# Seven block products for both token halves of the up-projection, the shared product seeded into other PSUM banks

### What is the reference?

```python
def _conv_ffn(x, w_up, conv_w, w_down):
    g, u = jnp.split(x @ w_up, 2, axis=-1)                   # (B, S, D_FF) each
    return (jax.nn.silu(_causal_dwconv(g, conv_w)) * u) @ w_down
...
    for i in range(DEPTH):
        ...
        h = _rmsnorm(x, f_norm[i])
        x = x + _conv_ffn(h, f_w_up[i], f_conv[i], f_w_down[i])
    return _rmsnorm(x, final_norm)
```

### What does the change do?

Blocks 3 to 10 take seven products for both halves of the tokens, so the two plain units of those blocks (64 matmuls) become a second quad (56). The second half gets token sums of its own (`XT`), made during block 2 and block 3, and the buffers of the down-projection's weight sums move. The first product is shared by two results: before, ScalarE copied it to SBUF and VectorE added the sixth pair of products (A12) to it there; now ScalarE copies it into two further PSUM banks (`gc`, `uc`), and TensorE sums A12 onto it in place. The banks come from a table, since successive quads hand them on in another order. The weight sums, hidden sums and differences move to other places in VectorE's order. The DMA scratch size is halved. The diff, cut to its core:

```diff
 
+BOTH = range(3, NBLK)
...
+        for r, hh in ((1, 0), (0, 0)) + (((1, 1), (0, 1)) if blk in BOTH else ((0, 1), (1, 1))):
             j = 2 * blk + r
...
+def bank_table(layer):
+
+    quads, units, downs = {}, {}, {}
+    for e in range(8):
+        units[e] = early_banks(layer, e)
+    order = units[6][0] + units[6][1] + units[7][0] + units[7][1]
+    for t in range(3):
+        for blk in BLOCKS[t]:
+            if blk > 2 and blk - 1 in BOTH and blk not in (4, 8):
+                ga, ua, gb, ub, gc, uc, x, y = order
+            else:
+                ga, gc, ua, uc, gb, ub, x, y = order
+            quads[blk, 0] = (ga, ua, gb, ub, gc, uc, x, y)
+            if blk in BOTH:
+                quads[blk, 1] = (x, y, gb, ub, gc, ga, ua, uc)
+                ga, ua, gb, ub, gc, uc, x, y = quads[blk, 1]
+                order = (x, y, gb, ub, gc, ga, ua, uc)
+                down = (x, y, gb, ub, gc, ga, uc, ua)
+            else:
+                units[4 * blk + 2] = tuple(sorted((x, y))), tuple(sorted((gb, ub)))
+                units[4 * blk + 3] = tuple(sorted((gc, ga))), tuple(sorted((ua, uc)))
+                order = down = sum((units[e][w] for e in (4 * blk + 2, 4 * blk + 3) for w in range(2)), ())
+        downs[t] = order = down
+    return quads, units, downs
...
+        self.WT1 = sb("wt1", [128, 4, 512], BF16)
+        self.WT2 = self.G[1][:, 0:1024].bitcast(BF16).rearrange("p (k c) -> p k c", c=512)
+        in_s = self.S[:].rearrange("p h v -> p (h v)").bitcast(BF16).rearrange("p (k c) -> p k c", c=512)
+        in_sb = both[:].rearrange("p i w -> p (i w)").rearrange("p (k c) -> p k c", c=512)
+        in_gb = self.GB[0][:].bitcast(BF16).rearrange("p (k t) -> p k t", t=512)
+        self.XT = [(self.XT1, self.XT2, self.XT4), (in_s, in_sb, in_gb)]
 
         self.CX1 = self.XT1
...
+    def unheld(self, layer, blk):
+
+        if blk in (4, 8):
+            return self.v_add, PBASE[(PH_F0, PH_F1)[layer] + blk // 4]
+        return self.v_h, 44 * layer + 4 * blk
 
...
+                    self.pe_quad(layer, blk, 0)
+                    if blk in BOTH:
+                        self.pe_quad(layer, blk, 1)
+                    else:
+                        self.pe_unit(layer, 4 * blk + 2)
+                        self.pe_unit(layer, 4 * blk + 3)
                 if t < SEVEN:
...
+            if hh:
+                pe.wait_ge(*(self.unheld(layer, blk) if n < 2 else (self.v_quad, 4 * (q - 1) + n - 1)))
...
         for gu in range(2):
-            pe.wait_ge(self.v_quad, 6 * q + 1 + gu)
-            product((gb, ub)[gu], gu, A12, lambda k: XN[:, 4 + k, FIRST], True)
-        pe.wait_ge(self.v_wup, 2 * q + 2)
+            product((gc, uc)[gu], gu, A12, lambda k: XN[:, 4 + k, FIRST], False)
+        pe.wait_ge(self.v_wup, 2 * m + 2)
         for gu in range(2):
-            pe.wait_ge(self.v_quad, 6 * q + 3 + gu)
+            pe.wait_ge(self.v_quad, 4 * q + 3 + gu)
             product((ga, ua)[gu], gu, S4, lambda k: XN[:, 4 + k, SECOND], False)
...
+    def pe_after_up(self, layer, t, k):
+
+        pe = self.pe
+        blk = BLOCKS[t][-1]
+        last = 44 * layer + 4 * blk + 4
+        if blk in BOTH:
+            q = quad_no(layer, blk, 1)
+            if k < 2:
+                pe.wait_ge(*self.unheld(layer, blk))
+            elif k < 4:
+                pe.wait_ge(self.v_quad, 4 * q + k - 1)
+            elif k < 6:
+                pe.wait_ge(self.a_quad, 8 * q + 3 + k)
+            else:
+                pe.wait_ge(self.v_h, last)
+        elif k // 2 % 2:
+            pe.wait_ge(self.v_h, last - 2 + k // 4 + 1)
+        else:
+            pe.wait_ge(self.a_gc, plain(layer, 4 * blk + 2 + k // 4) + 1)
...
                 elif r == 2:
@@ -1306,9 +1374,12 @@
             for e in range(2 if layer == 0 else 0, 8):
                 self.act_unit(layer, e)
             for blk in range(2, NBLK):
...
+        seeded(1)
+        copied(1, PS[:, gc, :], ga, 1.0)
+        seeded(2)
+        copied(2, PS[:, uc, :], ua, 1.0)
+        act.wait_ge(self.v_t0, 44 * layer + second - 1)
         copied(3, G2[:, 514:1026], gb, -1.0)
+        after_plain = hh == 0 and blk - 1 not in BOTH and blk not in (4, 8)
+        if not after_plain and (hh or leads_quad(second - 1)):
+            self.act_silu(layer, second - 1)
+        if blk > 2:
+            pblk, phh = QUADS[QUADS.index((blk, hh)) - 1]
+            act.wait_ge(self.v_h, 44 * layer + 4 * pblk + 2 * phh + 1)
         copied(4, self.U22, ub, -1.0)
+        if after_plain:
+            self.act_silu(layer, second - 1)
         copied(5, G2[:, 2:514], ga, -1.0)
         copied(6, self.U21, ua, -1.0)
-        act.wait_ge(self.v_h, 44 * layer + 4 * blk)
-        last_tap(second, 3)
+        act.wait_ge(self.v_quad, 4 * q + 3)
+        last_tap(second)
+        act.wait_ge(self.v_t0, 44 * layer + first - 1)
+        copied(11, G1[:, 2:514], gc, 1.0)
         copied(13, G1[:, 514:1026], ga, 1.0)
-        act.wait_ge(self.a_quad, 7 * q + 7)
-        last_tap(first, 5)
+        act.wait_ge(self.a_quad, 8 * q + 8)
+        last_tap(first)
         self.act_silu(layer, second)
-        self.act_silu(layer, first)
+        if hh and not leads_quad(first) or blk not in BOTH:
+            self.act_silu(layer, first)
 
...
-            self.norm_sum(layer, u - 4)
+            self.norm_sum(layer, 0, u - 4)
+        elif u == 10:
+            self.norm_sum(layer, 1, 0)
+            self.norm_sum(layer, 1, 1)
+        elif u == 11:
+            self.norm_sum(layer, 1, 3)
         self.dve_taps(layer, u, 1)
         self.dve_taps(layer, u, 0)
         if 5 <= u < 8:
             self.hidden_diff(layer, 0, u - 5)
-        elif u >= 8 and u % 4 == 2 and final:
-            self.weight_sum(layer, t, 0)
-        elif u % 4 == 3 and final:
-            self.weight_sum(layer, t, 2)
-        elif u >= 8 and u % 4 == 3 and blk + 1 < NBLK:
-            self.up_weight_sum(layer, blk + 1, 0)
         if u == 7:
             self.up_weight_sum(layer, 2, 0)
+        elif u == 11:
+            self.up_weight_sum(layer, 3, 0)
...
+        final = hh and blk in (3, 7)
+
+        if blk == 2:
+            self.hidden_diff(layer, 0, 3)
+        elif blk == 3 and hh == 0:
+            self.norm_sum(layer, 1, 2)
+        elif hh == 0 and blk not in (4, 8):
+            self.up_weight_sum(layer, blk, 1)
+        if hh == 1 and t == 1 and within in (1, 2):
+            self.hidden_diff(layer, 1, 2 * within - 2)
+            self.hidden_diff(layer, 1, 2 * within - 1)
+        elif hh == 0 and blk == 7:
+            self.hidden_sum(layer, 1, 0)
+            self.hidden_sum(layer, 1, 1)
+        elif final:
+            self.weight_sum(layer, t, 0)
+        if hh == 0:
+            self.zero_halo(second)
+            self.zero_halo(first)
 
...
-        arrived(11, 6)
-        vector.tensor_tensor(G1[:, 2:514], G1[:, 2:514], PS[:, gb, :], ALU.add).then_inc(self.v_quad, 1)
-        arrived(12, 6)
-        vector.tensor_tensor(self.U11, self.U11, PS[:, ub, :], ALU.add).then_inc(self.v_quad, 1)
         self.dve_taps(layer, second, 1)
         self.dve_taps(layer, second, 0)
+        if blk == 3 and hh == 0:
+            self.hidden_sum(layer, 0, 0)
+            self.hidden_sum(layer, 0, 1)
+        elif final:
+            self.weight_sum(layer, t, 2)
+        elif hh == 1 and blk + 1 < NBLK:
+            self.up_weight_sum(layer, blk + 1, 0)
         self.dve_taps(layer, first, 1)
         self.dve_taps(layer, first, 0)
         dve.wait_ge(self.a_silu, 44 * layer + second + 1)
-        dve.wait_ge(self.v_quad, 6 * q + 6)
-        vector.tensor_tensor(self.H[:, H2, 0:512], A2[:, 0:512], self.U21, ALU.mult)
-        vector.tensor_tensor(self.H[:, H2, 512:1024], A2[:, 512:1024], self.U22, ALU.mult).then_inc(self.v_h, 1)
+        dve.wait_ge(self.v_quad, 4 * q + 4)
+        vector.tensor_tensor(self.H[:, H2, lo], A2[:, 0:512], self.U21, ALU.mult)
+        vector.tensor_tensor(self.H[:, H2, hi], A2[:, 512:1024], self.U22, ALU.mult).then_inc(self.v_h, 1)
         dve.wait_ge(self.a_silu, 44 * layer + first + 1)
         dve.wait_ge(self.p_quad, 14 * q + 14)
-        vector.tensor_tensor(self.H[:, H1, 0:512], A1[:, 0:512], self.U11, ALU.mult)
-        vector.tensor_tensor(self.H[:, H1, 512:1024], A1[:, 512:1024], PS[:, ua, :], ALU.mult).then_inc(self.v_h, 1)
+        vector.tensor_tensor(self.H[:, H1, lo], A1[:, 0:512], PS[:, uc, :], ALU.mult)
+        vector.tensor_tensor(self.H[:, H1, hi], A1[:, 512:1024], PS[:, ua, :], ALU.mult).then_inc(self.v_h, 1)
+        if final:
+            self.weight_sum(layer, t, 1)
...
```

More of the change, by code:

```diff
@@ L80 @@
 UNITS = unit_table()
+UNIT_OF = {(j, hh): e for e, (j, hh, _, _, _) in enumerate(UNITS)}
 UBASE = [0, 16, 32, 44]
@@ L86, with quad_no @@
 A11, A12, A21, A22, S3, S1, S2, S4 = range(8)
-PLAIN = 26
+PLAINS = [e for e in range(44) if e < 8 or e % 4 >= 2 and e // 4 not in BOTH]
+QUADS = [(blk, hh) for blk in range(2, NBLK) for hh in range(2) if hh == 0 or blk in BOTH]
 def plain(layer, e):
```

(142 more changed lines are left out.)

124 lines of the change are left out of this document (54 added, 70 removed).

### What does the profiler show before the change?

One profiled execution on the slowest core, in us unless ns is written; L12 is line 12 of the kernel. 1 busy time (PEld: TensorE's weight loads), 2 busy tenths in 40 slices (PEclk: granted clock), 3 DMA queues, 4 the chain that ended last, 5 costly groups with the idle time before them and its releaser, 6 DMA issues.

```text
span 1365.7 us, 20450 instructions; the slowest of 8 cores (1362.8 to 1365.7 us)
## 1 busy us (share of the span) xinstructions
PE 1337.8 (98%) x6386; PEld 602.2 (44%) x6386; DVE 1056.6 (77%) x1426; ACT 643.8 (47%) x1139; POOL 209.8 (15%) x319
## 2 busy tenths in 40 slices
PE   7999999999999999999999999999999999999997
PEld 3444444444444444444444444444444444444443
DVE  5766666668899788977798777775889788897778
ACT  5756775644530555035564333355452155503556
POOL 6223211211200121111100001001011012101200
PEclk9999999999999999999999999999999999999999
DMA  9984423926661765436576444356274276534625
GB/s 215 195 196 97 86 55 66 133 57 86 87 84 16 91 80 77 63 49 75 71 117 91 47 47 63 49 99 101 30 95 64 35 87 78 77 48 63 82 55 218
DMA packets 139643, 116.99 MB, mean 86 GB/s; under 512 B 85009, under 2 KB 118033, under 8 KB 139538
## 3 DMA queue, kind: packets, MB, share of 16 engines
q0 software_dynamic: 53552, 76.79, 41.7%
q1 hardware_dynamic: 85984, 38.90, 12.9%
q10 hardware_dynamic: 2, 0.00, 0.0%
HBM read 155.74 MB, written 8.39 MB: 120 GB/s over the span
## 4 chain that ended last, share of the span: by engine, by line
PE 83%; DVE 7%; issue 4%; ACT 4%; DMA 1%; POOL 1%; DVEq 0%; ACTq 0%; SPq 0%; POOLq 0%
PE PS L1022 19%; PE PS L1039 15%; PE PS L1153 13%; PE PS L876 7%; PE PS L1101 6%; PE PS L1182 4%; PE PS L1229 4%; PE PS L1201 4%; PE PS L931 3%; PE PS L1248 3%; PE PS L793 3%; DVE ffn_ga L2066 2%; DVE ffn_ga L2070 2%; ACT ffn_ga L1552 1%; DMA wring<-a_w_in 1%
## 5 line engine op out<-in xcount | busy, mean ns | idle before, releaser
L1022 PE MATMUL PS<-xn,wring 128*128 128x512 bf16 x1664 | 362.7, 379 | 0.0
L1022 PEld LDWEIGHTS PS<-xn,wring 128*128 128x128 bf16 x1664 | 162.7, 98 | 196.3 <-issue 0.2
L1552 ACT ACTIVATE ffn_ga<-ffn_ga 128x1024 f32<-128x1024 f32 x88 | 93.0, 1057 | 150.4 <-DVE ffn_ga L2070 150.4
L1567 ACT ACTIVATE ffn_ga<-PS 128x512 f32<-128x512 f32 x72 | 42.8, 595 | 226.4 <-PE PS L1039 226.4
L1785 DVE TENSOR_TENSOR X<-X,PS 128x512 f32<-128x512 f32 x224 | 139.4, 679 | 6.7 <-PE PS L1153 6.4
L1039 PE MATMUL PS<-xn,wring 128*128 128x512 bf16 x576 | 130.2, 379 | 0.0
L1153 PE MATMUL PS<-wring,hh 128*128 128x512 bf16 x512 | 113.1, 379 | 1.8 <-DVE hh L2110 1.8
L1729 DVE TENSOR_TENSOR X<-X,PS 128x512 f32<-128x512 f32 x128 | 83.5, 680 | 25.4 <-PE PS L931 17.3
L2110 DVE TENSOR_TENSOR hh<-ffn_ga,PS 128x1024 bf16<-128x1024 f32 x52 | 63.5, 1221 | 49.4 <-ACT ffn_ga L1552 49.3
L1340 ACT ACTIVATE xtm<-X 128x1024 bf16<-128x1024 f32 x68 | 71.9, 1057 | 57.3 <-DVE X L1729 47.4
L1039 PEld LDWEIGHTS PS<-xn,wring 128*128 128x128 bf16 x576 | 56.4, 98 | 67.9
(11 more groups left out here) (200 smaller groups left out, 2084.4 us busy)
## 6 DMA issues: line engine op xcount, KB each, us to landing
wring<-f_w_up POOLq DMA_DIRECT2D x80, 256.0 KB, 10.2
wring<-f_w_up POOLq DMA_DIRECT2D x40, 512.0 KB, 9.3
wring<-f_w_down POOLq DMA_DIRECT2D x44, 256.0 KB, 9.2
X<-x SPq DMA_DIRECT2D x16, 512.0 KB, 5.4
out<-X SPq DMA_DIRECT2D x16, 512.0 KB, 2.6
wring<-b_w_in POOLq DMA_DIRECT2D x12, 512.0 KB, 12.3
X<-x POOLq DMA_DIRECT2D x8, 512.0 KB, 15.6
wring<-a_w_in POOLq DMA_DIRECT2D x8, 256.0 KB, 14.0
```

The source lines that it names most:

```text
L1022: ins = mm(self.PS[:, b0 + t, :], w[:, gu, 2 * jb + kc // 4, kc % 4 * 128:(kc % 4 + 1) * 128], self.XN[:, kc, c:c + 512], start=(kc == 0), ...
L1552: self.nc.scalar.activation(A[:], A[:], AF.Silu).then_inc(self.a_silu, 1)
```

### What were the times without the change?

| | us |
|---|---|
| time, median of 3 runs | 1368.9 |
| profiled execution, time | 1366.97 |
| its span, slowest core | 1365.7 |
| PE (TensorE matmul) busy | 1337.8 (98%) |
| DVE (VectorE) busy | 1056.6 (77%) |
| ACT (ScalarE) busy | 643.8 (47%) |
| POOL (GpSimd) busy | 209.8 (15%) |

### What happened to the run time?

The kernel now needs 0.96% more time.

The changed kernel takes 1382.7 us (median of four runs) where the kernel before takes 1368.9: ratio 1.0096, 95% interval 1.0079 to 1.0114. It is slower by about one per cent. One of the four runs of each kernel was slow (1537.5 us after, where the granted clock of one die was 0.86 to 0.88, and 1523.4 before) and counts in the medians but not in the ratio; the other three after the change took 1380.2, 1380.7 and 1384.7 us.

A forecast was written before the change was run, and what follows sets the result against it. The prediction took TensorE to bound the kernel where the change acts. It summed 1368.9 - 27.7 saved + 8 of block stalls + 12 at the down-projections to about 1361 us, and predicted 1360 us, range 1345 to 1374.

The forecast's parts named there:

- 20 us of stalls: TensorE's priced waits: 8 us for VectorE in blocks 3, 5, 6 and 7 of two layers, 12 us at four down-projections.
- The saving: Up-projection, TensorE: 8 matmuls fewer in each of 8 blocks in 2 layers, 128 at 0.217 us, at most 27.7 us.
- VectorE left without slack: Seven-product blocks: about 11.2 us a half, with memsets and two weight sums about 24.2 us a block, against TensorE's 24.3.
- the idle time behind ScalarE's copy: Each seven-product half: VectorE's taps wait for ScalarE's scaled copy and halo copy, so some 0.7 us of idle returns.
- Stalls of 1 us: Blocks 3, 5, 6 and 7, which also carry hidden or token sums: 1 us each, 8 us in two layers.
- The slower way that the prediction named: VectorE can't follow: all 32 halves lose about 1 us beyond the 20 counted, about 1390 us; over 2% slower: chance 0.04.
- 3 us more at each of four down-projections: Wait for hidden rows behind the last half's long VectorE chain, with two weight sums of 1.22 us: 12 us in all.

### Why was the prediction wrong?

The forecast was 1360 us, a small gain; measured were 1382.7 us, ratio 1.0096 to the kernel before, outside the range of 1345 to 1374. The direction was missed because the costs were priced too low: the sum had 20 us of stalls, and TensorE lost 35.3 us more than before, with 2.8 us behind it that the sum left out. The saving and the place of the cost, VectorE's chain, were right.

- **The saving, 27.7 us.** Right: 128 matmuls fewer at 0.216 us. With VectorE's side sums (sums of weights, tokens and hidden rows) cut to a sixteenth of their columns, the changed kernel took 1352.5 us beside 1368.05 before, so 15.5 us of the saving reach the time there.
- **VectorE left without slack, about 24.2 us a block against 24.3 of TensorE.** Right: one half took VectorE 11.2 us from first add to last multiply, as forecast, the idle time behind ScalarE's copy came back at 0.83 us (forecast 0.7), and a half with two differences of hidden rows took 12.3 us on both engines.
- **Stalls of 1 us in each of blocks 3, 5, 6 and 7, 8 us in two layers.** This step failed: TensorE's loss in blocks 3 to 10 rose by 19.7 us. Block 3 alone lost 10.2 us in two layers, where 2 was priced, and before 0.2. The four token sums that its second half needs (7.0 us of VectorE a layer) were put into blocks 2 and 3; they held up the weight sum that block 3's third pair of products waits for, and TensorE waited 2.6 us. The prediction counted VectorE's work per block and did not look at which product waits for which sum. With these token sums cut to a sixteenth of their columns, block 3 lost 3.2 us and the ratio to the kernel before was 1.0034. Block 7 lost 4.4 us, where 2 was priced, and the halves of the remaining blocks at most 0.9 each. The slower way that the prediction named, about 1 us more in every one of the 32 halves, is not what happened either: 22 of them lost about 0.5 us or less, and the loss gathered where sums stand.
- **3 us more at each of four down-projections, 12 us.** Mis-sized: 15.5 us. The wait for hidden rows was 2.7 us longest (10.8 in all, before 1.8), so 9.0 us more of waits, less than priced. But TensorE's granted clock fell to its lower level for 3.4 us behind the wait, which costs 1.7 us each time, 6.8 us on a core with all four; the sum had no term for it. With the down-projection's weight sums cut to a sixteenth of their columns, the wait was 1.6 us, the clock stayed up and the four stages lost 6.8 us in place of 17.8. That the 12 us came so near to 15.5 is partly luck, as the clock made up for waits that were shorter.
- **No term for what follows.** The convolution stage between the two feed-forwards grew by 1.3 us and the end by 1.5. VectorE's last multiply of layer 0's up-projection ended 5.2 us after the first matmul of the last down-projection before, and 7.1 us after the change; it adds the projection's results later, and the first product of the convolution stage waits 1.1 us for such an add, where before it didn't wait. With the side sums cut, the 7.1 us stayed and so did the growth (1.5 us each), so it isn't the sums'. That the lag makes the 2.8 us is read from the traces and wasn't tried.

The main cause of the loss is shown: VectorE's side sums, put into a chain of adds, taps and multiplies that has no slack once both halves take seven products. Cut to a sixteenth of their columns they give back 27 of the 39 us that TensorE lost in the changed kernel, and 28 us of time. In the kernel before, where each block kept a plain half, nearly the same cut gave 4.8 us. The strongest rival, the latency of the chain itself and the one buffer that ScalarE's fourth copy of each half waits for, holds the smaller part: 12 us stay lost without the sums, and doubling the buffer, with all sums kept, took 1.5 us off TensorE's loss. How much of the change would be left if the sums were made elsewhere at full size wasn't tried.

The Trainium skill, page "TensorE: Matmul & The Clock Gate", section "Part 1: The HAM clock gate", says that TensorE's clock has two levels, 1.2 and 2.4 GHz, and that idling takes it to the lower one. The trace agrees: behind a wait of 2.70 us weight loads stood 0.42 us apart, and 0.216 us elsewhere.

### What carries over to other kernels?

Before matmuls are taken away at the price of side work, lay the side engine's chain of one period beside TensorE's new period: when they come out equal, TensorE pays for sums put into it, and most where a product waits for the sum or for what stands behind it. Here 54.7 us of VectorE's sums cost TensorE 27.0 us, where with slack 42.6 us had cost 3.4. Price each sum by the product or stage that waits for it, not by the engine's mean load; VectorE's busy share was only 79% here, and 77% before. Where a phase begins with the hidden rows of the half just ended, the end of that half's chain counts, and a long wait there may also cost clock.

### What did the runs show of the hardware?

In the changed kernel TensorE's clock fell to half for 3.4 us behind the waits of 2.7 us for hidden rows, in 30 of the 32 places (four on each of eight cores). With the down-projection's weight sums cut the waits were 1.6 us, and it fell behind none of the 32; there it fell in block 3 instead, behind waits of 2.6 us, once on seven cores and twice on one, as it did twice on one core of the changed kernel. Where the clock fell, a wait of 2.7 us so cost 4.4 us. Multiplying in PSUM banks that ScalarE had seeded cost TensorE little: its waits for those copies were 0.8 us in the whole changed kernel, on each of its cores.
